# Weight splitting four units ahead with the remainder written over the raw weights, attention heads two and three steps apart, and fillers cut into single units

## The chip, the cores and the metric

The kernel runs on one core of one Trainium2 chip. The metric is device time in microseconds (us), the median of several executions of the whole program. The engines are TensorE (PE; PEld is its weight loads), VectorE (DVE), ScalarE (ACT), GpSimd (POOL) and SyncE (SP), which here issues the loads of weights.

## What is computed

Two blocks of two layers each on 256 tokens of width 1024, in float32. Cut to what the change touches:

```python
# first block, layer l
proj = rms_norm(x, ln_mix_pre[l]) @ w_in[l]           # 256 x 7.5k columns
y_mla = softmax attention of 8 heads over latents; y_conv = 31-tap convolution; y_ret = retention of 4 heads
x = x + rms_norm((gated sum of the three) @ w_out[l], ln_mix_post[l])
x = x + rms_norm((silu(h @ w_gate) * (h @ w_up)) @ w_down, ln_ffn_post[l])
# second block, layer l
mod = silu(c) @ w_ada[l] + b_ada[l]                    # shifts, scales and gates of the layer
q, k, v, iq, ik, iw, z, xbc, dt, ga, gm = split((rms_norm(x) * (1 + sc1) + sh1) @ w_in[l])
# attention: 16 heads of 64; each query keeps the 64 keys with the best index scores
o_attn = softmax((q k^T) / 8 over kept keys) @ v @ w_attn_o[l]
xbc = silu(causal 4-tap convolution of xbc)            # 24 tiles of 128 channels
o_ssm = norm(scan(xbc, dt) * silu(z)) @ w_ssm_o[l]
x = x + g1 * ((sigmoid(ga) * o_attn + sigmoid(gm) * o_ssm) @ w_out[l])
x = x + g2 * ((silu(gate) * val) @ w_down[l])          # gate, val = 3-tap convolution of h @ w_up[l]
```

## The kernel before

**Units of weights.** All large products go through one stream of 672 units. A unit is up to 128 x 1024 float32 numbers (512 KB): four k-tiles of 256 columns where the weights stand still in TensorE and the tokens move (a column unit, 24 matmuls of 256 columns), or two k-tiles of 512 columns where the tokens stand still (a token unit, 12 matmuls of 512). For each unit SP loads it into a ring `raw`; ACT rounds it to `w_hi` (`hi`, line 1190 and after, recorded at L1185); DVE (L1701) or POOL (L2400) writes the remainder `raw - w_hi` to `w_lo` (`lo`); PE multiplies with both parts (L629) and marks the unit used. POOL takes one unit in three, and one in two in the first block's gate and up products. `RAW, SPLIT = 5, 4`: five `raw` buffers, four of `w_hi` and four of `w_lo`. SP may load unit u when unit u-5 is split; `hi(u)` needs unit u landed and unit u-4 used. In its program each engine does `hi` or `lo` of unit u+3 where PE does unit u (`AHEAD = 3`).

**The order of the work** is written out once in `program`, and each engine runs the same outline with its own generators. `run` drains a stage; `weave(main, (filler, rate))` takes `rate` steps of a filler at each `yield` of the main stage. Linear stages serve as fillers under attention, retention, selection and the scan. A step of a filler is a group of columns (two column units) or half a group of tokens (two token units); ACT and DVE, in the same step in which they split the second unit, wait until PE has used it and then empty the bank. An engine works strictly in the order of its program: what waits holds up everything behind it.

**Attention of the second block** (16 heads a layer): PE makes scores of head i (4 matmuls), filler, turns the probabilities of head i-1 (3 transposes, L1082), multiplies head i-2 with v (4 matmuls), filler. DVE adds the mask and takes the maximum (L2249), waits for ACT's exponentials (L1188), takes the reciprocal (L2256); POOL scales the probabilities (L2575); ACT copies the turned ones out of bank 5 (`probT`). Under it run 12 groups of `xbc` (24 column units), with four-tap convolutions on DVE, and the chain of the time steps (`time_steps`).

**Latents of the first block**: `latent_squares`, a step of filler, `latent_norms`, a step of filler, `key_rope`, `queries`. **Modulation**: 48 steps of DVE a layer (two multiply-adds of 128x512 each, from a ring that POOL's queue loads with 512 KB each) are woven under `gate_up` and `w_down`.

## Time and profile before

| | |
|---|---|
| median of three runs | 2705.9 us (2704.77 to 2712.01) |
| the profiled execution's own time | 2710.6 us |
| its span, first to last instruction | 2708.8 us |
| mean granted TensorE clock | 0.954 |
| busy: PE, PEld, DVE, ACT, POOL | 91%, 76%, 66%, 48%, 36% |
| loaded from HBM | 408 MB, 151 GB/s over the span |

Durations below are of the profiled execution. PE's busy time covers matmuls at either of its two clocks (1.2 and 2.4 GHz; granted clock 0.50 and 1.00 in the rows); a wait of PE is listed with what ended it.

### The profile page before, as it was taken

The page shows a single profiled execution, that of the slowest core. Times are in us where ns is not written, and L with a number is a line of the kernel's source. Part 1 is how long each engine was busy: PE and PEld are TensorE (multiplying, and loading weights), DVE is VectorE, ACT ScalarE, POOL GpSimd, SP SyncE. Part 2 cuts the span into 40 slices and gives each one's busy share as a digit, 9 for nine tenths or more (in the row PEclk, how much of TensorE's full clock was granted, in tenths as well). Part 3 has the DMA queues.
Part 4 walks back from the last instruction along what each step waited for, and adds up shares of the span by engine and source line. Part 5 has one row for each costly group of instructions (what it writes and reads, how often), then busy time and mean ns, then how long its engine had stood idle before and what let it go on. Part 6 is the DMA issues. An engine that isn't in the chain of part 4 may idle for free.

```text
span 2708.8 us, 34833 instructions
## 1 busy us (share of the span) xinstructions
PE 2469.4 (91%) x13652; PEld 2047.3 (76%) x13652; DVE 1776.8 (66%) x2678; ACT 1297.4 (48%) x2040; POOL 981.6 (36%) x638
## 2 busy tenths in 40 slices
PE   6999899998998899999878989999998878999998
PEld 5777778876787678787667668898786766677997
DVE  4677679845876699635666565786437664666783
ACT  5455454454464544343345354565432444554663
POOL 1342446422422466333223443233233232532332
PEclk9999999998999999999888899999998988999999
DMA  5344469852354499644323235455542332244554
GB/s 179 98 121 147 163 234 331 288 152 90 109 165 153 125 333 334 217 129 125 93 86 94 80 107 156 140 158 177 160 141 85 105 91 86 77 135 150 167 158 138
DMA packets 270883, 411.77 MB, mean 152 GB/s; under 512 B 12736, under 2 KB 156224, under 8 KB 270400
## 3 DMA queue, kind: packets, MB, share of 16 engines
q1 hardware_dynamic: 256192, 356.07, 42.7%
q0 software_dynamic: 14528, 53.48, 5.5%
q8 instruction: 108, 1.77, 0.3%
q14 instruction: 55, 0.45, 0.1%
HBM read 408.45 MB, written 1.05 MB: 151 GB/s over the span
## 4 chain that ended last, share of the span: by engine, by line
PE 49%; DVE 29%; ACT 12%; issue 7%; POOL 2%; DMA 1%; DVEq 0%; SPq 0%; ACTq 0%; POOLq 0%
PE bank L629 49%; DVE arena L1726 6%; ACT w_hi L1185 5%; DVE w_lo L1701 5%; DVE tmp L1726 4%; DVE prob L1726 3%; DVE tmp L1718 2%; DVE probT L1726 2%; DVE arena L1718 2%; ACT prob L1188 1%; POOL arena L2415 1%; ACT L1187 1%; ACT arena L1187 1%; ACT arena_r L1187 1%; POOL w_lo L2400 1%
## 5 line engine op out<-in xcount | busy, mean ns | idle before, releaser
L629 PE MATMUL bank<-w_hi,arena_r 128*128 128x512 f32 (+1 forms) x3264 | 1046.4, 397 | 40.4 <-DVE w_lo L1701 12.0
L1185 ACT ACTIVATE w_hi<-raw 128x1024 fp32r<-128x1024 f32 (+1 forms) x672 | 692.2, 1050 | 609.6 <-PE bank L629 588.0
L1701 DVE TENSOR_TENSOR w_lo<-raw,w_hi 128x1024 fp32r<-128x1024 f32 (+1 forms) x432 | 617.5, 1442 | 555.4 <-ACT w_hi L1185 553.2
L2400 POOL TENSOR_TENSOR w_lo<-raw,w_hi 128x1024 fp32r<-128x1024 f32 (+2 forms) x240 | 592.0, 2467 | 825.1 <-ACT w_hi L1185 824.0
L629 PE MATMUL bank<-arena_r,w_hi 128*128 128x256 f32 x4288 | 807.4, 290 | 21.2 <-POOL w_lo L2400 10.3
L629 PEld LDWEIGHTS bank<-w_hi,arena_r 128*128 128x128 f32 x3264 | 622.5, 192 | 182.7 <-DVE w_lo L1701 20.9
L629 PEld LDWEIGHTS bank<-arena_r,w_hi 128*128 128x128 f32 x4288 | 685.4, 196 | 52.0 <-issue 27.0
L629 PE MATMUL bank<-w_lo,arena_r 128*128 128x512 f32 (+1 forms) x1632 | 639.4, 392 | 0.0
L629 PE MATMUL bank<-arena_r,w_lo 128*128 128x256 f32 x2144 | 614.8, 287 | 0.0
L629 PEld LDWEIGHTS bank<-arena_r,w_lo 128*128 128x128 f32 x2144 | 420.6, 196 | 0.0
L629 PEld LDWEIGHTS bank<-w_lo,arena_r 128*128 128x128 f32 x1632 | 314.1, 192 | 61.3
L2415 POOL TENSOR_TENSOR arena_r<-tmp,arena_r 128x512 fp32r<-128x512 f32 x46 | 59.8, 1306 | 212.1 <-ACT arena_r L1185 212.1
L1185 ACT ACTIVATE arena<-bank 128x512 f32<-128x512 f32 (+2 forms) x100 | 58.7, 592 | 128.0 <-PE bank L629 128.0
L1726 DVE SCALAR_TENSOR_TENSOR arena<-arena,vec 128x241 f32<-128x241 f32 (+14 forms) x240 | 118.9, 557 | 0.0
L2575 POOL TENSOR_SCALAR prob<-prob,stat 128x128 f32<-128x128 f32 x64 | 48.2, 766 | 189.6 <-DVE stat L2256 189.6
L2517 POOL DMA_DIRECT2D arena<-in_w_ada x96 | 69.6, 725 | 89.7 <-DVE probT L1726 48.2
L1726 DVE SCALAR_TENSOR_TENSOR probT<-arena,cact,probT 128x512 f32<-128x512 f32 x84 | 98.5, 1172 | 3.6
L1187 ACT ACTIVATE prob<-prob 128x384 f32<-128x384 f32 (+1 forms) x94 | 52.4, 558 | 96.2 <-DVE prob L1723 75.7
L1726 DVE SCALAR_TENSOR_TENSOR prob<-arena,cact,prob 128x512 f32<-128x512 f32 x84 | 96.0, 1142 | 3.8
L1185 ACT ACTIVATE arena_r<-tmp 128x512 fp32r<-128x512 f32 x46 | 29.1, 632 | 141.3 <-DVE tmp L1718 84.4
L2415 POOL TENSOR_TENSOR prob<-prob,arena 128x384 f32<-128x384 f32 x64 | 63.7, 999 | 77.4 <-ACT prob L1187 77.0
L1188 ACT ACTIVATE prob<-prob,stat 128x128 f32<-128x128 f32 x64 | 28.6, 447 | 129.3 <-DVE stat L1722 129.3
(184 smaller groups left out, 2455.7 us busy)
## 6 DMA issues: line engine op xcount, KB each, us to landing
raw<-in_w_in SPq DMA_DIRECT2D x284, 512.0 KB, 3.8
raw<-in_w_up SPq DMA_DIRECT2D x132, 512.0 KB, 4.6
arena<-in_w_ada POOLq DMA_DIRECT2D x96, 512.0 KB, 6.6
raw<-in_w_down SPq DMA_DIRECT2D x88, 512.0 KB, 4.7
raw<-in_w_gate SPq DMA_DIRECT2D x44, 512.0 KB, 5.5
raw<-in_w_out SPq DMA_DIRECT2D x32, 512.0 KB, 4.4
raw<-in_w_so SPq DMA_DIRECT2D x32, 512.0 KB, 4.3
raw<-in_w_ro SPq DMA_DIRECT2D x16, 512.0 KB, 4.0
```

Source lines behind the costliest of these rows:

```text
L629: return e.matmul(out, lhsT, rhs, start=start, stop=stop, skip_group_check=skip)
L1185: return e.activation(out, in_, func, scale=scale)
L1187: return e.activation(out, in_, func, bias=bias, scale=scale)
L1188: return e.activation(out, in_, func, bias=bias, scale=scale, accum_out=acc)
L1701: e.tensor_tensor(w_lo[u % SPLIT][:, 0:n * width], raw[u % RAW][:, 0:n * width], h.bitcast(F32), ALU.subtract).then_inc(*up("lo_by_vector" ...
L1718: return e.tensor_tensor(out, a, b, op).then_inc(*up(sem, *event))
L1726: return e.scalar_tensor_tensor(out, a, s, b, op0, op1).then_inc(*up(sem, *event))
L2400: e.tensor_tensor(w_lo[u % SPLIT][:, 0:n * width], raw[u % RAW][:, 0:n * width], h.bitcast(F32), ALU.subtract).then_inc(*up("lo_by_gpsimd" ...
L2415: return e.tensor_tensor(out, a, b, op).then_inc(*up(sem, *event))
L2517: e.dma_start(mod_ring[m % 6].rearrange("p (t n) -> p t n", t=2), w[k0 * P:(k0 + 2) * P, b * 512:b * 512 + 512].rearrange("(t p) n -> p t ...
L2575: e.tensor_scalar(p[:, t, 0:n], p[:, t, 0:n], st[:, 6 + t:7 + t], None, ALU.mult).then_inc(*up("po_attention", "attention prob", l, h))
```

## The change

`RAW, SPLIT` become 8 and 5, so `AHEAD` becomes 4: hi and lo of unit u+4 stand where PE does unit u. `w_lo` has no memory of its own: `w_lo[i]` lies on `raw[i]`, and the remainder is written over the raw weights. The memory stays at 13 unit buffers. SP loads unit u when unit u-8 is used by PE, no longer when an earlier one is split. Linear stages yield after every unit; all rates are adapted so that the mean share of filler stays the same, and `some(filler, 2)` stands where `next(filler)` stood. On ACT and DVE the emptying of a column group moves from the step of its last unit to the filler's next step. In attention the turning is two and the product with v three steps behind the scores; the reciprocal and POOL's scaling come one step later; ACT's copy of head i-3 precedes the exponentials of head i. Two waits are added for memory that now could be overwritten early: PE's `gate_rows` waits for "mixed split", ACT's `conv_norm` for "ret o".

```diff
-RAW, SPLIT = 5, 4
+RAW, SPLIT = 8, 5
...
+def some(steps, n):
+    for _ in range(n):
+        next(steps, None)
...
         run(stage("latent_squares", l))
-        next(filler)
+        some(filler, 2)
         run(stage("latent_norms", l))
...
-        weave(stage("mla", l), (filler, 0.55), (conv, 0.9), (decay, 0.6))
+        weave(stage("mla", l), (filler, 1.1), (conv, 0.9), (decay, 0.6))
...
-        weave(stage("retention", l), (filler, 1.4), (conv, 0.9))
-        weave(filler, (conv, 2.0))
+        weave(stage("retention", l), (filler, 2.8), (conv, 0.9))
+        weave(filler, (conv, 1.0))
...
-        weave(stage("gate_up", l), (modulation, 1.7))
-        weave(stage("linear", l, "w_down"), (modulation, 3.0))
+        weave(stage("gate_up", l), (modulation, 0.85))
+        weave(stage("linear", l, "w_down"), (modulation, 0.6))
...
-        weave(stage("attention", l), (filler, 0.4), (steps, 0.4))
+        weave(stage("attention", l), (filler, 0.8), (steps, 0.4))
...
-        w_lo = [sb(f"w_lo{i}", [P, UNIT], F32R) for i in range(SPLIT)]
+        w_lo = [nc.alloc_sbuf_tensor_at(f"w_lo{i}", [P, UNIT], F32R, offset=raw_at + 4 * UNIT * i) for i in range(RAW)]
...
                 if u >= RAW:
-                    q.wait_ge(*at("split", u - RAW))
+                    q.wait_ge(*at("unit used", u - RAW))
...   # tensor, attention
-                for i in range(AH + 2):
+                for i in range(AH + 3):
...
-                    if 1 <= i <= AH:
-                        h = i - 1
+                    if 2 <= i < AH + 2:
+                        h = i - 2
                         q.wait_ge(*(at("attention probT", l, h - 1) if h else at("head scaled", l, 7)))
...
-                    if i >= 2:
-                        h = i - 2
+                    if i >= 3:
+                        h = i - 3
...   # scalar and vector, groups (gpsimd alike)
                     for u in L.units(i):
                         ahead(u)
+                        yield None
                     if wait:
                         q.wait_ge(*at("unit used", L.last(i)))
                     yield i, L.first_slot + i, bank_at(L.first_slot + i)
...   # vector, attention
+                    if 1 <= i <= AH:
+                        h = i - 1
+                        st = stat[h % 4]
+                        q.wait_ge(*at("attention exp", l, h))
+                        e.reciprocal(st[:, 6:8], st[:, 4:6]).then_inc(*up("ve_attention", "attention recip", l, h))
                     if i < AH:
...
                         ts("ve_attention", ("attention max", l, h), st[:, 2:4], st[:, 0:2], -scale, None, ALU.mult, None)
-                        q.wait_ge(*at("attention exp", l, h))
-                        e.reciprocal(st[:, 6:8], st[:, 4:6]).then_inc(*up("ve_attention", "attention recip", l, h))
```

## Rows read from the trace of the kernel before

**Rows 1.** Page, parts 1 and the head: busy us (share) xinstructions.

```profile
span 2708.8 us, 34833 instructions
PE 2469.4 (91%) x13652; PEld 2047.3 (76%) x13652; DVE 1776.8 (66%) x2678; ACT 1297.4 (48%) x2040; POOL 981.6 (36%) x638
```

**Rows 2.** Waits of PE, whole span: total us, times, longest us.

```profile
PE bank L1082 <- POOL prob L2575: 33.6, 12, 8.3
...
PE bank L629 <- POOL w_lo L2400: 19.3, 11, 3.0
PE bank L1082 <- ACT probT L1185: 17.8, 6, 5.2
...
PE bank L629 <- DVE w_lo L1701: 14.4, 14, 3.4
PE bank L895 <- POOL prob L2470: 13.2, 4, 4.7
```

**Rows 3.** Windows: attention of layer 0, a calm filler pair, a calm head.

```profile
1338.27:1477.20 138.93, 109.24 (x706) 92.48 (x705) 91.26 (x209) 62.51 (x161) 42.20 (x38) 0.87 0.32 91
1449.36:1455.31 5.95, 5.95 (x50) 5.82 (x49) 2.75 (x11) 3.59 (x9) 2.48 (x3) 1.00 0.31 103
1455.31:1457.43 2.12, 2.12 (x12) 1.29 (x12) 2.12 (x1) 1.51 (x3) 1.38 (x1) 1.00 0.00 0
```

**Rows 4.** Groups by line, DVE, attention of layer 0 (1338.27 to 1477.20).

```profile
L1701 DVE TENSOR_TENSOR w_lo<-raw,w_hi 128x1024 fp32r<-128x1024 f32 x15 | 25.7, 1725 | 16.3 <-ACT w_hi L1185 16.3
...
L2256 DVE RECIPROCAL stat<-stat 128x2 f32<-128x2 f32 x15 | 2.5, 166 | 15.8 <-ACT prob L1188 15.8
```

**Rows 5.** Timeline, the end of that stage: the way of head 15.

```profile
1466.05 4.32 DVE L1726 SCALAR_TENSOR_TENSOR arena<-tmp,vec,arena 128x255 f32<-128x255 f32 x6 [0.76 <-ACT arena L1187]
...
1471.28 0.40 ACT L1188 ACTIVATE prob<-prob,stat 128x128 f32<-128x128 f32 x1 [4.91 <-DVE stat L1722]
...
1472.56 1.51 POOL L2575 TENSOR_SCALAR prob<-prob,stat 128x128 f32<-128x128 f32 x2 [5.07 <-DVE stat L2256]
...
1474.21 0.87 PE L1082 MATMUL bank<-con,prob 128*128 128x128 f32 x3 [8.30 <-POOL prob L2575]
```

**Rows 6.** Second block's gate and up products, layer 0: PE's waits, then two timelines.

```profile
PE bank L629 <- POOL w_lo L2400: 7.4, 4, 2.1
...
1773.82 2.36 POOL L2400 TENSOR_TENSOR w_lo<-raw,w_hi 128x1024 fp32r<-128x1024 f32 x1
...
1776.24 0.50 PE L629 MATMUL bank<-arena_r,w_hi 128*128 128x256 f32 x2 [1.77 <-POOL w_lo L2400]
```

**Rows 7.** Windows: a low-clock spell, the same stage without, a stream of token units.

```profile
1815.60:1819.00 3.40, 3.40 (x18) 3.40 (x17) 3.32 (x3) 0.85 (x2) 2.38 (x1) 0.50 0.89 275
...
1823.00:1826.40 3.40, 3.40 (x31) 3.40 (x30) 1.75 (x2) 2.92 (x5) 1.30 (x1) 1.00 0.70 242
...
1880.00:1900.00 20.00, 20.00 (x90) 16.57 (x89) 8.57 (x10) 7.73 (x8) 4.80 (x2) 1.00 0.74 232
```

**Rows 8.** Timelines of ACT, DVE, PE at the latents, layer 0.

```profile
47.73 0.60 ACT L1187 ACTIVATE arena<-bank 128x512 f32<-128x512 f32 x1 [0.46 <-PE bank L629]
...
49.65 0.84 ACT L1187 ACTIVATE tmp<-bank,eps_col 128x256 f32<-128x256 f32 x2
...
50.15 1.75 DVE L1919 RECIPROCAL tmp<-tmp 128x256 f32<-128x256 f32 x1 [7.30 <-ACT tmp L1187]
...
57.78 1.22 PE L629 MATMUL bank<-con 128*128 128x512 f32 x1 [3.79 <-DVE tmp L1718]
```

**Rows 9.** Loads into `raw`, 390 to 520 us, where modulation is loaded too.

```profile
DMA to landing us min/median/max: 4.2/6.3/11.5
```

**Rows 10.** `w_lo` on DVE, whole span (ns min/median/max); one such beside POOL's.

```profile
L1701 DVE TENSOR_TENSOR w_lo<-raw,w_hi x432: 615/1226/3450, 18.7 to 2691.8; 128x1024 fp32r<-128x1024 f32 x143, 128x512 fp32r<-128x512 f32 x1
...
1385.73 2.41 POOL L2400 TENSOR_TENSOR w_lo<-raw,w_hi 128x1024 fp32r<-128x1024 f32 x1
1385.90 3.32 DVE L1701 TENSOR_TENSOR w_lo<-raw,w_hi 128x1024 fp32r<-128x1024 f32 x1 [1.73 <-ACT w_hi L1185]
```

More of the change, by code:

```diff
@@ L272, in program @@
         iq = stage("linear", l, "iq")
-        next(iq)
+        some(iq, 2)
         run(stage("head_rstd", l))
@@ L277, in program @@
         run(stage("linear", l, "ik"))
-        next(filler)
+        some(filler, 2)
         run(stage("index_key", l))
-        next(filler)
+        some(filler, 2)
         run(stage("index_query", l))
         heads = stage("norm_heads", l)
-        weave(stage("select", l), (heads, 1.0), (filler, 1.0))
+        weave(stage("select", l), (heads, 1.0), (filler, 2.0))
         run(heads)
@@ L294, in program @@
             next(silu, None)
-            next(z, None)
+            some(z, 2)
         run(silu)
@@ L300, in program @@
         filler = stage("linear", l, "ga")
-        weave(stage("scan", l), (filler, 0.15))
+        weave(stage("scan", l), (filler, 0.3))
         run(filler)
@@ L1314, in linear_tokens @@
                             product_hi(l, 5)
+                    if not whole:
                         yield
@@ L1350, in linear @@
                 elsewhere = ("conv_a", "dt")
-                for i, g, ps in groups(l, name, name not in elsewhere):
+                for step in groups(l, name, name not in elsewhere):
+                    if step is None:
+                        yield
+                        continue
+                    i, g, ps = step
                     pair = ps[:, :, :]
@@ L1562, in attention @@
                 nk, scale = [P, S], HD ** -0.5
-                for i in range(AH + 2):
+                for i in range(AH + 3):
+                    if i >= 3:
+                        h = i - 3
+                        q.wait_ge(*at("attention turned", l, h))
+                        if h > 1:
+                            q.wait_ge(*at("attention out", l, h - 2))
+                        pt = probT[h % 2]
+                        act(pt[:, 0, :], banks[5][:, 0, :], ACT.Copy)
+                        act(pt[:, 1, P:S], banks[5][:, 1, P:S], ACT.Copy).then_inc(
+                            *up("ac_attention", "attention probT", l, h))
                     if i < AH:
@@ L1866, in linear_tokens @@
                             product_lo(l, 5)
+                    if not whole:
                         yield
@@ L2411, in groups @@
                         ahead(u)
+                        yield None
                     yield i
```

115 lines of the change are left out of this document (59 added, 56 removed).

## The prediction

> **What bounds the kernel now.** Start with the page. PE is busy 91% of the span [rows 1], so nearly all of the kernel is TensorE's work, and 2708.8 - 2469.4 = 239 us are idle. The change removes no instruction and adds none: it can only shorten idle time and the stretches at the low clock that follow it. The list of PE's waits says where they lie [rows 2]: 33.6 + 17.8 = 51.4 us ahead of the turning of attention's probabilities (L1082), 19.3 + 14.4 = 33.7 us ahead of units whose remainder is late, 13.2 us in the first block's attention (L895). Most of the rest stands at norms, at the start and in selection, in orders of work that stay. Next the windows of the second block's attention [rows 3]: 138.9 us in layer 0 (138.9 in layer 1). A calm pair of filler units takes 5.95 us there and a calm head 2.12, so its 12 pairs and 16 heads need 71.4 + 33.9 = 105.3 us at the full clock. The stage is 33.6 us longer: 138.93 - 109.24 = 29.7 idle, and 3.9 because the granted clock is 0.87 on average (level 0.50 in parts of it). That is the largest place, twice.
>
> **Attention's distances (A).** The timeline of head 15 shows what PE waits for [rows 5]. DVE is in the convolution of a filler group (4.32 us, to 1470.37) although the scores are long made; then mask and maximum, exponentials from 1471.28, POOL from 1472.56 for 1.51, and PE turns at 1474.21 after 8.30 idle: 3.84 us of chain behind 4.3 of somebody else's work. Now a head is turned two steps after its scores, not one. A step of PE is 105.3 / 16 = 6.6 us, so there are 13.2. The chain gets longer, because the reciprocal now stands behind DVE's helping of filler: 3.84 + 4.32 + one remainder of 1.23 [rows 10] = 9.4, under 13.2. At the end of the stage PE has two units (5.95) and the turning and products of two heads (under 4.2) between scores and turning of head 15: 6 to 10 us against 9.4, so 0 to 3.4 are left of the 8.3. DVE also stops standing still: 15.8 us before reciprocals and 16.3 before remainders [rows 4]. ACT's copy of head i-3 goes ahead of the exponentials and waits for a turning made a step earlier. I do not take the whole 33.6: DVE was busy 91.3 us and would have to fit that into 105.3, at 87% and in strict order. I leave 3.4 for the end and 5.2 for DVE: **25 a layer, 50 in all**. Bounds: 11 in all, if DVE and POOL take turns throughout (first rival), to 64.
>
> **One more unit ahead (B).** In the second block's gate and up products PE has waits like the one at 1776.24: POOL finished the remainder at 1776.18, behind the rounding that ACT made late, and PE had stood 1.77 us; 7.4 us of this kind in four waits in this stage [rows 6]. Now hi and lo of a unit are due a unit earlier in every program, and have its time as a reserve: 20 / 90 x 12 = 2.67 us for a token unit [rows 7], 5.95 / 2 = 2.97 for a column unit [rows 3]. The 25 waits are at most 3.4 us [rows 2]; a long one leaves 0.7. The 3.4 ones stand at the start of `w_down`, where three modulation steps used to stand in a row on DVE; these are now 0.6 after each unit (and 38 instead of 41 under `gate_up`: 44 yields x 0.85 against 24 x 1.7, each with 0.99 at the start). I leave 2 for long ones and 3 at the start of the gate and up products, where units themselves land late: 33.7 - 5 = 28.7. After such waits the clock is low: 18 matmuls in 3.40 us at 0.50 where the same stage makes 31 at 1.00 [rows 7], a cost of 13 x 3.40 / 31 = 1.4. Six spells follow these waits, at 518.6, 1088.6, 1815.6, 1853.2, 2590.5 and 2648.5, the last twice as long: 7 x 1.4 = 10. **Together 39.** Bounds: 20, if half of the waits are shortage and not lateness, to 44.
>
> **Emptying a step later (C).** At the latents ACT must wait for PE's second filler unit, copies its result from 47.73 and computes the roots only from 49.65; DVE idled 7.30 us for them, and PE then stands 3.79 us for the rotated key [rows 8]; the same 3.8 in layer 1. After the change ACT needs only the first of these units, 2.97 us earlier, rounds the next (1.06) and takes the root: at about 47.73 - 2.97 + 1.06 = 45.8, and DVE some 3.8 us earlier. Both waits go (7.6), and two low spells (1.4 each) shrink: **9**, bounds 0 to 12.
>
> **Fillers of one unit (D).** In the first block's attention the distances stay; only the filler stands more evenly. Of 13.2 us [rows 2] I take **3**, bounds 0 and 13.
>
> **What costs nothing, and what covers it.** SP now waits until unit u-8 is used, and `hi(u)` until u-5 is: three units, 8.0 us, are left for a load that lands in 6.3 (median) where modulation loads compete [rows 9]. The slowest, 11.5, comes 3.5 late, and then rounding and remainder (1.06, and up to 3.45 [rows 10]) have the four units that PE still holds, 10.7 us. Nothing but the next loads stands behind SP's wait; nothing is moved past the w_ada loads in POOL's queue. If that cover were gone, each late load would cost its lateness. Writing the remainder over its own input is the same instruction; I cost it at nothing. `gate_rows` waits for a split that DVE made four units earlier, `conv_norm` for a remainder that POOL makes at the end of retention; behind the first stand PE's `w_out2` products, behind the second only ACT's scaling of the convolution: nothing. A bank is emptied one filler step later, and PE comes back to a bank after two more column groups, 4 x 2.97 = 11.9 us: nothing (third rival). Fewer gaps also mean that DVE and POOL meet more often; I put **4** back for the streams outside attention.
>
> **Sum.** 50 + 39 + 9 + 3 - 4 = 97 us. 2710.6 - 97 = 2613.6 for an execution like the profiled one. That one was 4.7 us above the median of the three runs, so the forecast is **2609 us**, 3.6% faster. Differences under 0.3%, about 8 us, can't be told from no change.
>
> **Rivals.** *First: DVE and POOL take turns.* One remainder on DVE took 3.32 us instead of 1.23; POOL's ran from 1385.73 to 1388.14, DVE ended 1.08 us after it [rows 10]. If every POOL instruction of the stage held DVE up like that, DVE's 91.3 and POOL's 42.2 us [rows 3] would stand one behind the other, 133.5 of the present 138.9: A would be 11, not 50, and the time 2648; with half of B lost for the same reason, 2667. For it: a mean of 1725 ns for remainders in this stage against a median of 1226 everywhere [rows 4, 10]. Against it: DVE's 91.3 contain such holds already, and 2.12 us of a calm head pass with DVE busy throughout and POOL for 1.38 of them. The Trainium skill ("SBUF — State Buffer", section on the two separate sides) speaks for this rival: a DVE operation with two SBUF inputs and a GpSimd operation share a port pair under an exclusive lock, and the second one waits for the whole instruction. By that rule, taken to its end, the sum is the 2648; the row at 1385.90 agrees with it.
>
> *Second: the waits move and nothing is won.* If the turning then waits for something else of the same length, or the split streams are short of an engine, the time stays within 8 us of 2706. Against it: ACT is busy 48%, POOL 36% [rows 1], and each chain above was late, not full.
>
> *Third, slower: banks.* Emptying one step later keeps a bank from PE. It decides where ACT's or DVE's emptying falls more than 11.9 us behind PE's last matmul of a group; then each of some 58 column groups under a weave (12 and 17 a layer) makes PE wait. To undo 97 us it takes 1.7 us at each, a little under one head's 2.12; at one unit's delay (2.97) the time would be 2609 + 172 = 2781. Against it: no bank is named in the long waits [rows 2].
>
> **Chances.** Forecast, 2575 to 2640: 0.64. First rival, 2640 to 2690: 0.19. More than forecast (bounds 64, 44, 12 and 13: down to 2573 and a little under): 0.08. Second rival: 0.04. Third: 0.05. So faster 0.91, same 0.04, slower 0.05. The range of 8 in 10 takes the forecast and most of the first rival: 2572 to 2667.
>
> **What would show it.** Attention's two stages end after about 114 us each, with 8 or 9 us of idle PE; the lines L1082 behind POOL and ACT fall from 51 to under 15 us, and DVE no longer idles before reciprocals. The waits for `w_lo` fall from 34 to about 5 us, and the six spells vanish. The 3.8 us at the latents are gone. Mean granted clock rises from 0.954 to about 0.97. SP's waits are then ended by PE, not by DVE and POOL. The prediction is wrong if attention stays above 130 us with PE waiting for POOL's scaling or for remainders (first rival), or if emptied banks appear as PE's long waits (third).

## The result and the profile after

The changed kernel takes **2678.7 us** (median of four runs, 2676.5 to 2680.2) against 2709.0 of the kernel before on the same chip: a ratio of 0.9888, with a 95% interval of 0.9868 to 0.9908. That is 30 us faster. The forecast was 2609, with a range from 2572 to 2667: the direction was right, the gain a third of the forecast.

The head of the page after; it answers to [rows 1].

```profile
span 2674.7 us, 34834 instructions
PE 2459.7 (92%) x13652; PEld 2045.5 (76%) x13652; DVE 1793.0 (67%) x2678; ACT 1285.2 (48%) x2036; POOL 978.9 (37%) x638
```

PE's idle time fell from 239 to 2674.7 - 2459.7 = 215 us; the mean granted clock rose from 0.954 to 0.960. PE's waits over the whole span (total us, times, longest us) show that much of the gain was paid for with new or longer waits:

```profile
...
PE bank L634 <- DVE arena L1741: 27.1, 10, 5.2
PE bank L634 <- DVE arena_r L1733: 23.6, 12, 5.8
PE bank L1087 <- ACT probT L1190: 18.3, 14, 3.0
PE bank L634 <- ACT arena L1192: 15.3, 6, 3.7
...
PE bank L706 <- DVE tmp L1733: 9.9, 2, 5.0
PE bank L634 <- DVE w_lo L1715: 9.3, 8, 3.6
PE bank L900 <- POOL prob L2497: 8.6, 6, 3.1
PE bank L1087 <- POOL prob L2602: 8.2, 2, 4.1
```

Against [rows 2] the turning of the second attention (L1082, now L1087) waits 26.5 us, not 51.4, but its wait for ACT's copies is as long as before (18.3 against 17.8). The waits for DVE's remainders fell from 14.4 to 9.3, those for POOL's 19.3 are gone from the list. The line `L706 <- DVE tmp L1733` is new: 5 us at the last turning in each layer's `gate_up`. The line `L634 <- ACT arena` stands under retention, where PE begins a group of `g1`, `w_o` or `g2` and ACT has yet to empty the bank; before it was shorter:

```profile
PE bank L629 <- ACT arena L1187: 10.3, 4, 3.1
```

The second attention of layer 0, from the first score of head 0 to the last product of head 15, took 145.80 us before and takes 130.29 now (the windows hold the same 758 matmuls; first before, then after; columns as in [rows 3], whose window begins at the scores of head 1).

```profile
1331.47:1477.27 145.80, 116.11 (x758) 98.88 (x757) 95.62 (x218) 66.50 (x168) 45.98 (x41) 0.87 0.33 94
```

```profile
1343.19:1473.48 130.29, 115.25 (x758) 97.65 (x757) 94.38 (x218) 66.07 (x168) 45.22 (x41) 0.92 0.37 106
```

**Where the time went, stage by stage.** The trace gives the time at which PE ends the last unit of each product; the differences of these times, both layers together, are in the following table. The first column is the kernel before (us), the others are differences from it. `ring`, `distances` and `ring+units` are the parts of the change that are run alone below.

```
                               before    after    ring  distances  ring+units
cq to conv_a (latents)          173.6     -6.3    -1.7    +1.6       -3.9
rq to rg (first attention)      208.0     +7.0    +4.7    +0.1       +6.0
g0 to g2                        200.2     -7.9   -12.6    -2.6       -8.0
w_ro, w_pw                       84.3    +18.8    +1.6    +0.0      +17.9
gate0 to w_down                 429.0     -4.9   +10.2    -0.1       -5.0
z_b, dt (selection)             125.8    +10.7   +10.7    -0.1       +9.4
xbc, z_a (second attention)     326.8    -29.2    -0.7    -7.1      -22.2
ga (scan)                       127.5     -4.1    -8.6    -0.1       -4.0
w_ao to w_out2                  310.6    -14.7    -5.9    +0.0      -14.6
gate2 to w_down2                428.1     -4.4    -6.0    -0.2       -3.0
others                          290.2     +0.8    +2.1    +0.5       +2.3
sum                            2704.1    -34.2    -6.2    -8.0      -25.1
```

So 71.5 us are won and 37.3 lost. These are single profiled executions, and that of `ring` was the slowest of its twelve (2704.4 us); the medians below decide. The distances don't touch the first block, and yet their column differs there by up to 2.6 us: that much is scatter.

### The profile page after: what moved, and what is told of

Read it like the earlier page. It is cut to its first block, busy times and chain, and to the rows that moved or that the text cites. A ratio compares the mean times of both kernels' runs of the same rounds, so it can differ in the third digit from the quotient of the medians.

```text
span 2674.7 us, 34834 instructions
## 1 busy us (share of the span) xinstructions
PE 2459.7 (92%) x13652; PEld 2045.5 (76%) x13652; DVE 1793.0 (67%) x2678; ACT 1285.2 (48%) x2036; POOL 978.9 (37%) x638
## 4 chain that ended last, share of the span: by engine, by line
PE 44%; DVE 33%; ACT 12%; issue 7%; POOL 3%; DMA 1%; DVEq 0%; SPq 0%; ACTq 0%; POOLq 0%
PE bank L634 43%; DVE arena L1741 7%; DVE w_lo L1715 6%; ACT w_hi L1190 5%; DVE prob L1741 4%; DVE tmp L1741 3%; DVE tmp L1733 2%; DVE arena L1733 2%; DVE probT L1741 2%; POOL arena L2441 1%; ACT prob L1193 1%; ACT arena L1192 1%; POOL w_lo L2425 1%; ACT L1192 1%; ACT tmp L1190 1%
## 5 line engine op out<-in xcount | busy, mean ns | idle before, releaser
L634 PE MATMUL bank<-w_hi,arena_r 128*128 128x512 f32 (+1 forms) x3264 | 1049.0, 397 | 32.5 <-ACT arena L1192 15.3
L1715 DVE TENSOR_TENSOR w_lo<-raw,w_hi 128x1024 fp32r<-128x1024 f32 (+1 forms) x432 | 606.0, 1410 | 546.9 <-ACT w_hi L1190 544.3
L634 PE MATMUL bank<-arena_r,w_hi 128*128 128x256 f32 x4288 | 813.7, 292 | 16.1 <-ACT prob L1192 7.2
L634 PEld LDWEIGHTS bank<-w_hi,arena_r 128*128 128x128 f32 x3264 | 622.0, 192 | 175.1 <-ACT arena L1192 17.8
L634 PEld LDWEIGHTS bank<-arena_r,w_hi 128*128 128x128 f32 x4288 | 687.3, 197 | 52.5 <-issue 37.2
L634 PE MATMUL bank<-w_lo,arena_r 128*128 128x512 f32 (+1 forms) x1632 | 638.4, 391 | 0.0
L634 PE MATMUL bank<-arena_r,w_lo 128*128 128x256 f32 x2144 | 615.7, 287 | 0.0
L634 PEld LDWEIGHTS bank<-arena_r,w_lo 128*128 128x128 f32 x2144 | 421.4, 197 | 0.0
L634 PEld LDWEIGHTS bank<-w_lo,arena_r 128*128 128x128 f32 x1632 | 313.9, 192 | 59.9
L1741 DVE SCALAR_TENSOR_TENSOR arena<-arena,vec 128x241 f32<-128x241 f32 (+14 forms) x240 | 125.6, 585 | 0.0
L1741 DVE SCALAR_TENSOR_TENSOR arena<-tmp,vec,arena 128x255 f32<-128x255 f32 x144 | 94.8, 658 | 39.4 <-ACT arena L1192 35.1
L1741 DVE SCALAR_TENSOR_TENSOR probT<-arena,cact,probT 128x512 f32<-128x512 f32 x84 | 111.2, 1324 | 2.7
L1741 DVE SCALAR_TENSOR_TENSOR prob<-arena,cact,prob 128x512 f32<-128x512 f32 x84 | 107.7, 1282 | 2.3
```

Of the source, the lines that this page charges most:

```text
L634: return e.matmul(out, lhsT, rhs, start=start, stop=stop, skip_group_check=skip)
L1715: e.tensor_tensor(w_lo[u % RAW][:, 0:n * width], raw[u % RAW][:, 0:n * width], h.bitcast(F32), ALU.subtract).then_inc(*up("lo_by_vector", ...
L1741: return e.scalar_tensor_tensor(out, a, s, b, op0, op1).then_inc(*up(sem, *event))
```

## The experiments

All medians at once, each with its ratio to the kernel before on the same chip. None of these kernels leaves out work.

```
                         median us   ratio    95% interval
ring_alone                2698.2    0.9959   0.9945 to 0.9973
distances_alone           2703.7    0.9983   0.9969 to 0.9997
ring_and_units            2685.1    0.9915   0.9897 to 0.9933
copy_early                2686.3    0.9920   0.9902 to 0.9937
taps_split                2680.5    0.9884   0.9865 to 0.9903
taps_late                 2680.3    0.9890   0.9875 to 0.9905
conv_norm_later           2670.7    0.9850   0.9834 to 0.9866
modulation_spread         2663.5    0.9826   0.9809 to 0.9842
product_first             2650.9    0.9778   0.9762 to 0.9794
product_first_before      2686.5    0.9915   0.9902 to 0.9927
combined                  2630.6    0.9710   0.9696 to 0.9724
no_pool_remainders        2571.8    0.9492   0.9478 to 0.9506
before_no_pool            2603.8    0.9602   0.9584 to 0.9620
ring_units_no_pool        2569.5    0.9471   0.9451 to 0.9490
combined_no_pool          2563.8    0.9455   0.9437 to 0.9473
combined_no_pool_late     2570.9    0.9478   0.9460 to 0.9495
second_bank               2567.3    0.9468   0.9455 to 0.9481
second_bank_pairs         2560.8    0.9447   0.9435 to 0.9460
```

### The parts of the change alone

**Ring alone:** the kernel before with `RAW, SPLIT = 8, 5`, the remainder over its raw unit, and the waits that this needs.

> The kernel before with only the ring changed: eight raw buffers, five rounded ones, the remainder written over its raw unit, splitting four units ahead; fillers in halves of groups and attention's distances as before. Theory P (the forecast's: the 34 us of remainder waits were lateness, one unit of reserve removes most of them and the low-clock spells behind them): about 39 us faster, near 2670. Theory T (the trace of the changed kernel by stages: the reserve wins some 15 to 25 us at gate1, w_down, gate_up2 and w_so, and the 5 us lost at up5 in each layer come from the new modulation rates, which are not in this kernel): 2684 to 2694, up5 not longer than before. Theory S (the waits are shortage: the loops of ScalarE and VectorE are slower than TensorE, and any reserve is eaten once): 2700 to 2709, the waits only stand later.

2698.2, 12 us faster: between theory T and theory S. The stages show where: `g0 to g2` win 12.6 us, but `gate0 to w_down` get 10.2 longer and selection 10.7, and the 3.4 us wait at the start of `w_down` stands two units later, 3.6 us long. Of the 33.7 us of waits for remainders [rows 2] 22.5 stay (whole span):

```profile
PE bank L630 <- DVE w_lo L1705: 22.5, 14, 3.7
```

**Distances alone:** the kernel before with only the heads' loops changed.

> The kernel before with only attention's heads turned two steps and multiplied three steps after their scores; ring and fillers as before. Theory P (forecast): 50 us faster, near 2659, attention's stage 114 us. Theory T (the trace of the changed kernel: the single bank of the turned heads makes each turning wait for ScalarE's copy of the head before, which stands in ScalarE's order behind an exponential that waits for VectorE's maximum): 28 to 34 us faster, near 2678, TensorE's largest wait in the stage ended by ScalarE's probT copies. If the distances need fillers in units to pay (a column group in one step holds VectorE 5 us): under 15 us faster.

2703.7, 7 us faster where the forecast's term said 50. That is the last expectation's "under 15", but not its reason: with fillers in units the distances win no more (next run). PE's waits in this stage, layer 0 (columns as above), first before, then with the distances:

```profile
PE bank L1082 <- POOL prob L2575: 16.8, 6, 8.3
PE bank L1082 <- ACT probT L1185: 8.9, 3, 5.2
PE bank L629 <- DVE arena_r L1718: 4.0, 1, 4.0
```

```profile
PE bank L1082 <- ACT probT L1185: 17.9, 8, 4.4
PE bank L629 <- DVE arena_r L1718: 4.5, 2, 4.0
PE bank L1082 <- POOL prob L2578: 4.1, 1, 4.1
```

The wait for POOL's probabilities fell by 12.7 us, as the forecast said, and 9.0 of it stand again as a wait for ACT's copy of the head before, from the one bank of turned heads. DVE's own idle time moved in the same way, from the reciprocals to the remainders, for which ACT's rounding comes late (groups of DVE in the same stage, with the idle time before them at the end; before, then with the distances):

```profile
L1701 DVE TENSOR_TENSOR w_lo<-raw,w_hi 128x1024 fp32r<-128x1024 f32 x17 | 28.3, 1680 | 19.2 <-ACT w_hi L1185 19.2
...
L2256 DVE RECIPROCAL stat<-stat 128x2 f32<-128x2 f32 x16 | 2.7, 166 | 16.8 <-ACT prob L1188 16.8
```

```profile
L1701 DVE TENSOR_TENSOR w_lo<-raw,w_hi 128x1024 fp32r<-128x1024 f32 x17 | 24.1, 1439 | 28.6 <-ACT w_hi L1185 28.6
...
L2243 DVE RECIPROCAL stat<-stat 128x2 f32<-128x2 f32 x16 | 2.4, 152 | 3.2 <-ACT prob L1188 3.2
```

**Ring and units:** the changed kernel with the heads' loops of before.

> The changed kernel with attention's heads put back to one and two steps; the ring and the fillers in units stay. Theory P (forecast): B, C and D together 51 us faster than before, near 2658. Theory T (the trace of the changed kernel by stages: outside attention and z_a what is won and what is lost nearly cancel): 2700 to 2712, within 0.3 per cent of before; attention's two stages near their 139 us of before.

2685.1. In the table, the second attention wins 22 us by fillers in units without any distances; distances on top win 7 more there, and 6 in the median (the intervals overlap). Both theories were wrong here, since both had given attention's gain to the distances. The idle time of DVE that the units shorten is the one before the remainders, from 19.2 us to 7.2; that before the reciprocals stays (17.1):

```profile
L1715 DVE TENSOR_TENSOR w_lo<-raw,w_hi 128x1024 fp32r<-128x1024 f32 x17 | 25.2, 1482 | 7.2 <-ACT w_hi L1190 7.0
```

### Attention: what stands in the way of the distances

**Copy earlier:** ACT copies the turned head i-2 in the middle of its step i.

```diff
-                    if i >= 3:           # ahead of the exponentials of head i
-                        h = i - 3
+                    if 2 <= i < AH + 2:  # behind them and the first filler step
+                        h = i - 2
```

> The changed kernel, but ScalarE copies the turned head i-2 in the middle of its step i, ahead of its second filler step, not the head i-3 at the start of the step; nothing else. If the 18 us of turnings that wait for ScalarE's copy are a matter of ScalarE's order (the copy is ready to be made, and stands behind a rounding, an emptying and an exponential): they fall under 8 us and the kernel gets 8 to 15 us faster than the changed one, near 2666. Rival (VectorE is the bound of this stage, with 5 us of convolution taps ahead of each mask): TensorE then waits as long for POOL's probabilities or for scores' banks, and the time stays within 4 us of 2678.

2686.3, no gain over the changed kernel (8 us more in the median, and the intervals just overlap): waits for copies in the stage stay at 8.7 us. ACT's order alone is not it.

**The convolution's products in two threes, and all six one filler step later** (two kernels; the new order in VectorE's `linear`):

```diff
                     if step is None:
                         yield
+                        if late is not None:
+                            xbc_taps(late, 1)      # taps_late: all six
+                            late = None
                         continue
```

> The changed kernel, but VectorE makes the six convolution products of an xbc group in two threes, one in each of two filler steps, not all six in one. Theory T (5 us of products in a row make the next head's maximum late, the exponential behind it late, and ScalarE's copy of the turned head behind that): TensorE's waits for probT copies in attention fall from 8.7 us a layer to under 3, the tail's 4.1 under 3, and the time is 8 to 16 us below the changed kernel's 2678. Rival (VectorE has too little time in all in this stage, 93 of 130 us busy with holds by POOL): the waits only move, within 4 us of the changed kernel.

> The changed kernel, but VectorE makes all six convolution products of an xbc group one filler step later, behind the next unit's remainder, and in half of the groups behind the next head's maximum. Theory T (the loop of attention is exponential, emptying, products, next maximum, next exponential; ScalarE stands 5.7 us for VectorE's maximum, and VectorE then 2.5 us for ScalarE's emptying): the stage gets 5 to 9 us a layer shorter, 10 to 18 us below the changed kernel. Rival (not this loop but VectorE's load with POOL's holds): within 4 us of the changed kernel, as with the products in two threes.

2680.5 and 2680.3: no gain in either. Two lines of the first one's timelines, ACT's and DVE's, show what goes on instead:

```profile
1376.84 0.40 ACT L1193 ACTIVATE prob<-prob,stat 128x128 f32<-128x128 f32 x1 [5.74 <-DVE stat L1737]
```

```profile
1379.35 1.52 DVE L1741 SCALAR_TENSOR_TENSOR arena<-tmp,vec,arena 128x255 f32<-128x255 f32 x3 [2.54 <-ACT arena L1192]
```

ACT stands 5.74 us for DVE's maximum, and then DVE 2.54 for ACT's emptying, which is behind the exponentials: they hand the work to and fro. Cutting this at one place won nothing; my theory that the convolution's place sets the pace falls. The rival in both expectations, DVE's load in this stage, had forecast the same number, and these runs don't tell it from the to and fro.

### The second block's gate and up products: a loop, not lateness

In the changed kernel DVE makes the product of pair i-1 behind the convolution of gate i (2.03), ACT stands 4.58 us for it, and PE waits at 1789.76, two pairs later than the first wait in [rows 6]. Timelines of DVE, ACT and PE:

```profile
1782.49 2.03 DVE L1741 SCALAR_TENSOR_TENSOR prob<-tmp,vec,prob 128x255 f32<-128x255 f32 x4
1784.56 0.69 DVE L1733 TENSOR_TENSOR tmp<-tmp,prob 128x512 f32<-128x512 f32 x1
...
1798.14 0.69 DVE L1733 TENSOR_TENSOR tmp<-tmp,prob 128x512 f32<-128x512 f32 x1
```

```profile
1785.28 0.63 ACT L1190 ACTIVATE arena_r<-tmp 128x512 fp32r<-128x512 f32 x1 [4.58 <-DVE tmp L1733]
```

```profile
1789.76 0.47 PE L634 MATMUL bank<-arena_r,w_hi 128*128 128x256 f32 x2 [1.80 <-ACT prob L1192]
```

The edit, in the changed kernel and in the kernel before:

```diff
+                            if half == "gate2" and i:
+                                product(l, i - 1)
                             q.wait_ge(*at("fconv raw", l, n))
                             ...
-                            if half == "gate2" and i:
-                                product(l, i - 1)
```

> The changed kernel, but in the second block's gate and up products VectorE makes the product of pair i-1 ahead of the convolution of gate i, not behind it. Theory T (a loop of ScalarE and VectorE, 12.3 us for four units that take TensorE 11.5, in which ScalarE stands 4.6 to 5.9 us for VectorE's product, sets the pace; one more unit ahead only put off its first wait): ScalarE stands 2 us less in each pair, the loop is faster than TensorE, the waits in pairs 5 to 10 and at w_down2's start go, 5 to 9 us a layer, so near 2665. Rival (VectorE itself, held by POOL, is short): ScalarE waits elsewhere and the time stays within 4 us of the changed kernel.

> The kernel before (old ring, old fillers, old distances), but VectorE makes the product of pair i-1 ahead of the convolution of gate i. If the remainder waits of the second block's gate and up products are the pace of a loop of ScalarE and VectorE (theory T): they go without any unit more ahead; gate2 to w_down2, 213 and 215 us in the two layers before, come to 200 to 203 each, 20 to 26 us faster in all, near 2686. If they are lateness, as the forecast said, which needs the reserve of another unit: at most 4 us a layer, near 2703.

2650.9 and 2686.5: about 28 us and 24 us by swapping two steps of one engine, in either ring. The stages `gate2 to w_down2` lose 25 us in both. ACT's stand for the product shrinks to this (the changed kernel with the edit):

```profile
1778.06 0.63 ACT L1190 ACTIVATE arena_r<-tmp 128x512 fp32r<-128x512 f32 x1 [0.80 <-DVE tmp L1733]
```

In the kernel before, PE's waits for POOL's remainders from 1730 to 1900 us fall from four with 7.4 us [rows 6] to one:

```profile
PE bank L629 <- POOL w_lo L2400: 1.1, 1, 1.1
```

The waits that the forecast called late units were a pace. DVE's product comes every 12.2, 12.3 and 13.6 us in turn, 12.7 on average, in the kernel before as in the changed one, for four units that take PE 11.5; with the swap the average is 11.5. A unit more ahead puts the first wait off by two pairs and leaves their sum as it was: 8.3 us before and 8.7 after, for remainders and ACT's `prob`.

### Two edits that were costed at nothing

**The convolution's norm.** It is woven under `w_ro` at 0.5 a step, with 0.99 at the start, so it now begins after one unit, not two, and PE waits for DVE's convolution, then for POOL (timeline of PE in the changed kernel):

```profile
303.28 1.22 PE L634 MATMUL bank<-arena,con 128*128 128x256 f32 x2 [4.61 <-DVE arena L1741]
...
340.52 0.69 PE L706 MATMUL bank<-con,arena 128*128 128x128 f32 x2 [3.89 <-POOL arena L2441]
```

```diff
-        weave(stage("linear", l, "w_ro"), (stage("conv_norm", l), 0.5))
+        w_ro = stage("linear", l, "w_ro")
+        next(w_ro, None)
+        weave(w_ro, (stage("conv_norm", l), 0.5))
```

> The changed kernel, but the convolution's norm is begun after two units of w_ro, as before, not after one. Theory T (at one unit TensorE waits 4.6 us for the convolution's products, and everything behind is early for VectorE too): w_ro and w_pw, 9 to 10 us a layer longer than before in the changed kernel, give back 7 to 9 us a layer, 14 to 18 in all, near 2662. Rival (the products of the convolution end late because the last fillers of retention run later, so that a later start doesn't help): the wait moves to the second unit with the same end, within 4 us of the changed kernel.

2670.7, 8 us less: by stages 8.8 of the 18.8 lost at `w_ro` and `w_pw`, and 10.0 stay. In the kernels without POOL's remainders (below) the change loses 8.6 here, and with this edit 1.6: most of the 10.0 hangs on those remainders.

**The modulation's rates.**

```diff
-        weave(stage("gate_up", l), (modulation, 0.85))
-        weave(stage("linear", l, "w_down"), (modulation, 0.6))
+        weave(stage("gate_up", l), (modulation, 0.7))
+        weave(stage("linear", l, "w_down"), (modulation, 0.8))
```

> The changed kernel with the modulation at 0.7 step a unit under the first block's gate and up products and 0.8 under w_down, where it has 0.85 and 0.6. Theory T (VectorE is the bound under gate and up: 118 of 120 us busy, and its lateness is paid once, 5 us at the turning of the last product): the 6.8 us lost at up5 go, w_down stays within 2 us a layer, so 9 to 13 us faster than the changed kernel, near 2667. Rival (holds of VectorE by POOL's remainders set the lateness at up5 whatever the rate): up5 stays over 12 us and the time within 4 us of the changed kernel.

2663.5, 15 us less; `up5`, the last up product of a layer, goes from 14.3 and 14.5 us to 6.6 in both layers. DVE was the bound here: busy 118.21 of 120 us before the edit, 92.62 of 110 after it (windows, changed kernel, then this one):

```profile
390.00:510.00 120.00, 114.94 (x572) 96.75 (x571) 118.21 (x102) 50.21 (x58) 71.49 (x53) 1.00 0.93 323
```

```profile
390.00:500.00 110.00, 110.00 (x544) 92.95 (x544) 92.62 (x93) 48.05 (x54) 65.47 (x47) 1.00 0.92 310
```

**The three repairs together:**

> The changed kernel with three of the edits above: the convolution's norm after two units of w_ro, the modulation at 0.7 and 0.8, the product ahead of the gate's convolution. They lie in different stages, so if the gains are independent they add up: 4 to 5 + 4 to 4 + 8 + 8 + 13 + 12 by stages, 45 to 50 below the changed kernel's 2678, near 2630. If part of one is given back in the next stage: 2640 to 2650.

2630.6: they lie in different stages and add up.

### What POOL's remainders cost

Why was DVE so busy? Timelines of DVE, POOL and PE in the changed kernel:

```profile
499.23 0.75 DVE L1741 SCALAR_TENSOR_TENSOR prob<-arena,cact,prob 128x512 f32<-128x512 f32 x1
...
500.41 5.91 DVE L1741 SCALAR_TENSOR_TENSOR probT<-arena,cact,probT 128x512 f32<-128x512 f32 x1
```

```profile
500.28 0.72 POOL L2544 DMA_DIRECT2D arena<-in_w_ada  x1 [1.87 <-DVE prob L1741]
501.03 4.74 POOL L2425 TENSOR_TENSOR w_lo<-raw,w_hi 128x1024 fp32r<-128x1024 f32 x2
```

```profile
509.56 1.21 PE L706 MATMUL bank<-con,tmp 128*128 128x128 f32 x5 [4.96 <-DVE tmp L1733]
```

The same multiply-add takes DVE 0.75 us, and 5.91 where two remainders of POOL run beside it; it ends 0.55 us after them. I call this a hold. So I took POOL's remainders away:

```diff
-POOL_EVERY = 3
+POOL_EVERY = 1 << 20
...
-            every = 2 if u in ff_units else POOL_EVERY
+            every = POOL_EVERY
```

> The changed kernel with every remainder made by VectorE, none by POOL (240 of 2.46 us each less for POOL, 240 more for VectorE). Theory T (POOL's share relieves VectorE, holds are a minor cost): VectorE gets 24 us more work under each layer's gate and up products, where it is 98 per cent busy, and the kernel is 30 to 80 us slower than the changed one. First rival of the forecast (each remainder of POOL holds VectorE for as long as it runs, 2.4 us, so giving it to POOL costs VectorE more than the 1.22 us of making it): VectorE's instructions get shorter, up5 and attention lose their waits, and it is 10 to 30 us faster.

2571.8, 107 us below the changed kernel, by giving the busier engine 240 more instructions. Groups of DVE over the whole span (busy us, mean ns, idle before), changed kernel and this one:

```profile
L1715 DVE TENSOR_TENSOR w_lo<-raw,w_hi 128x1024 fp32r<-128x1024 f32 x426 | 600.0, 1416 | 531.2 <-ACT w_hi L1190 528.8
L1741 DVE SCALAR_TENSOR_TENSOR probT<-arena,cact,probT 128x512 f32<-128x512 f32 x84 | 111.2, 1324 | 2.7
...
L1733 DVE TENSOR_TENSOR tmp<-bank,arena 128x512 f32<-128x512 f32 x56 | 38.1, 685 | 42.7 <-PE bank L634 23.0 <-ACT tmp L1193 16.0 <-POOL arena L2441 3.6
```

```profile
L1715 DVE TENSOR_TENSOR w_lo<-raw,w_hi 128x1024 fp32r<-128x1024 f32 x660 | 821.8, 1260 | 489.1 <-ACT w_hi L1190 485.6
L1741 DVE SCALAR_TENSOR_TENSOR probT<-arena,cact,probT 128x512 f32<-128x512 f32 x84 | 62.9, 749 | 1.7
...
L1733 DVE TENSOR_TENSOR tmp<-bank,arena 128x512 f32<-128x512 f32 x56 | 37.8, 684 | 13.8 <-PE bank L634 11.6 <-ACT tmp L1193 2.1
```

The multiply-add with two inputs in SBUF falls from 1324 to 749 ns; the operation that takes one input from a PSUM bank stays (685 and 684). DVE as a whole is busy 1783.3 us with 240 remainders more, against 1793.0. The Trainium skill ("SBUF — State Buffer", section "SBUF: two separate sides") says that a GpSimd operation and a DVE operation with two SBUF inputs share a port pair under an exclusive lock, which the second waits out; the rows agree that one engine waits for the other, nearly in price too: 5.91 against 4.74 + 0.75 = 5.49. They don't show DVE as the second: its record begins 0.62 us ahead of POOL's remainders, while POOL was issuing a load (no run here shows the port itself). The 240 remainders would have added some 300 us to DVE (240 x 1.26), and it is 10 less busy: by this estimate holds had taken about 310 of its 1793 us. What else the edit brings, remainders that are ready sooner (1.26 us on DVE, 2.46 on POOL) and a freer POOL, is not told apart from the holds.

**Did the holds eat the change's gain?** The same edit in the kernel before:

> The kernel before with every remainder made by VectorE, none by POOL. The changed kernel came from 2678 to 2572 by this edit. If POOL's holds ate the change's gain (the forecast's terms were right in a kernel without them): before wins much less than the changed kernel by it, some 30 to 50 us, so 2660 to 2680, and the change is worth about 90 to 100 there. If the holds are a cost of their own, beside the change: before also wins about 107, near 2603, and the change is worth 30 there too. If holds and change cure the same waits: below 2590, the change worth under 20.

2603.8, 109 us below before. So the holds are a cost of their own: the change is worth 2603.8 - 2571.8 = 32 us without them (30 by the ratios, as the two ran on different chips), and 30 with them. The sum is alike, the stages are not: without holds the latents win 12.5 us, not 6.3, selection loses nothing, and the second attention wins 20.1, not 29.2. And the ring has little left to win: with the old ring and no remainder on POOL, PE's waits for remainders are

```profile
PE bank L629 <- DVE w_lo L1701: 2.0, 4, 0.6
```

in place of 33.7. The first rival of the forecast had the right mechanism, and B's waits go with POOL's remainders; the miss of the sum stays without them. DVE is as busy in these two kernels as with POOL's help, so what the distances are worth beside a less busy DVE stays open.

**Distances without holds:** ring and units, old distances, no remainders on POOL.

> The changed kernel with attention's heads one and two steps apart as before, and with no remainder on POOL. With POOL's remainders the distances were worth 6 us of the whole (2685 against 2678). If the holds kept them from paying: 2600 to 2620, 30 to 50 above the changed kernel without POOL's remainders, the difference in the attention stages. If the loop between VectorE and ScalarE (emptying, products, maximum, exponential) is the bound with or without holds: 2575 to 2585.

2569.5 against 2571.8 with the distances, and the intervals overlap: no gain of the distances can be seen then. The second attention's `xbc` and `z_a` are 19.2 us shorter than in the kernel before without holds, by the units, and 20.1 with the distances too.

**The repairs without holds, and the convolution later:**

> The three repairs (norm of the convolution after two units, modulation at 0.7 and 0.8, product first) and no remainder on POOL. The second block's gate and up products and up5 were already calm without POOL's remainders, so if these waits were the holds, product first and the modulation rates win nothing more: 2562 to 2568, by w_ro and w_pw alone. If each repair pays by itself: 2525 to 2540.

> The kernel of the run ahead of this one with the xbc convolution's products made one filler step later. With POOL's remainders this did nothing. If the holds were what filled the steps, the loop of exponential, emptying, products and maximum can now be cut: 6 to 12 us faster than without this edit. If the stage is bound otherwise: within 4 us of it.

2563.8: product first and the modulation rates win little now (`gate2 to w_down2` is 398.5 us with and without them, `gate0 to w_down` 4.0 less), the rest comes from `w_ro` and `w_pw` (+1.6 against before without holds, not +8.6). Without holds these loops were fast enough. The later convolution costs 7 us in the median (the intervals just overlap); it certainly wins nothing.

**A second bank, and pairs of units in the first attention:**

```diff
-                        q.wait_ge(*(at("attention probT", l, h - 1) if h else at("head scaled", l, 7)))
+                        q.wait_ge(*(at("dtT copied", l) if h == 7 else
+                                    at("attention probT", l, h - 2 if h > 7 else h - 1) if h else
+                                    at("head scaled", l, 7)))
...
-                                    done = e.transpose(banks[5][:, kt, t * P:(t + 1) * P],
+                                    done = e.transpose(banks[turned_in(h)][:, kt, t * P:(t + 1) * P],
...   # turned_in(h): 7 for odd heads from 7 on, else 5; ACT's copies read the same bank
-        weave(stage("attention", l), (filler, 0.8), (steps, 0.4))
+        weave(stage("attention", l), (filler, 0.8), (steps, 1.0))
```

The second kernel has this as well; `pairs` takes two steps of the filler at a time:

```diff
-        weave(stage("mla", l), (filler, 1.1), (conv, 0.9), (decay, 0.6))
+        weave(stage("mla", l), (pairs(filler), 0.55), (conv, 0.9), (decay, 0.6))
```

> The kernel with the three repairs and no remainder on POOL, in whose second attention the odd heads from 7 on are turned into a bank of their own (for that the time steps, which use that bank, are woven at 1.0, not 0.4, a filler step, to be done by then). If the single bank is what makes the turnings of heads 7 to 15 wait for ScalarE's copy of the head before: those waits, some 4 to 6 us a layer, go, and 8 to 12 us of the 2564. If it is the loop of ScalarE and VectorE, the copy is as late for the product of the same head: TensorE waits in its stead for probT at the product or for POOL's probabilities, within 4 us.

> The kernel of the run ahead of this one, whose first block's attention gets its fillers two units at a time again (0.55 a step). If the fillers in units lost the 5 us a layer in rq, rk and rv, since one unit, 2.9 us, and not two stands ahead of the last turnings (waits of 3.65 us there against 0.99): 4 to 6 us a layer come back, 8 to 12 in all against the run ahead. If the loss is of another origin (the stage begins earlier after the latents and only waits for the same end): within 4 us.

2567.3: not faster. PE's waits in the stage, layer 0, with one bank (combined_no_pool) and with two:

```profile
PE bank L1089 <- ACT probT L1192: 9.8, 6, 3.6
```

```profile
PE bank L1126 <- DVE side L2321: 7.9, 1, 7.9
PE bank L1103 <- POOL prob L2618: 3.6, 1, 3.6
PE bank L1103 <- ACT probT L1206: 2.8, 1, 2.8
PE bank L648 <- ACT probT L1206: 1.6, 1, 1.6
```

From head 7 on the turning no longer waits for a copy, but the time steps, which I had to move forward to free the bank, cost one wait of 7.9 us, and that pause may itself have given ACT and DVE the time to catch up. Whether two banks would make the distances pay stays open.

With pairs of units: 2560.8, the lowest median of this study, 6.5 us under the run ahead where 8 to 12 were expected. From `rq` to `rg` 3.7 and 4.0 us come back in the two layers. The last heads' turning (PE's timeline, with units, then with pairs):

```profile
150.21 0.55 PE L914 MATMUL bank<-con,prob 128*128 128x128 f32 x3 [3.65 <-POOL prob L2513]
```

```profile
148.46 0.55 PE L914 MATMUL bank<-con,prob 128*128 128x128 f32 x3 [1.77 <-POOL prob L2513]
```

## Why the prediction was wrong, step by step

- **A, the distances: 50 forecast, 7 measured alone (0.9983), 6 on top of the units (not clear of noise), none without holds. This is the step that failed.** The sentence "DVE would have to fit that into 105.3, at 87% and in strict order" saw the danger and priced it at 5.2 us. The chain of head 15 in [rows 5] was read as lateness that distance covers. In the run the wait for POOL fell as said (16.8 to 4.1 us a layer), and the wait for ACT's copy took its place (8.9 to 17.9). That wait was in [rows 2] already: PE may turn a head only when ACT has copied the one before out of bank 5. It is a wait for a bank, which distance does not cover, and the forecast took its 17.8 us in with the 51.4; "no bank is named in the long waits" misread the same row. Nor did DVE stop standing still: 13.6 us fewer before reciprocals, 9.4 more before remainders. Why the copy comes late stays open: an earlier place in ACT's order won nothing, and the second bank brought a wait of its own. The lower bound, 11 in all, was near, but the first rival had reached it by another way.
- **A's sum** gave the window of [rows 3] 12 pairs. It holds 22 units, so its calm need is 11 x 5.95 + 33.9 = 99.4 us, and of the 109.24 us busy about 10, not 3.9, go to the low clock (an estimate from these rows).
- **What did shorten attention was costed at nothing there:** fillers in units with the emptying a step later, 22 us in the two layers. Term C described this mechanism (ACT and DVE no longer wait, in the step in which PE makes the group's second unit, for that unit), but I applied it to the latents alone. DVE's shorter idle time before remainders fits it; that this is how the units win in attention is argued, not shown.
- **B, one more unit ahead: 39 forecast.** The ring alone won 12. Its bound "20, if half of the waits are shortage" was still too high, and lateness was the wrong reading: 22.5 of the 33.7 us stay with the ring, and without POOL's remainders 2.0 are left in the old ring. In the second block's gate and up products all of it was a pace, shown by product first in the kernel before. At `w_down` the three modulation steps in a row were cured by the rates (6.6 and 6.5 us), as the text said, but DVE paid it back at `up5` (6.8 and 7.0), where it was 98.5% busy.
- **C, the latents: 9 forecast; `conv_a` is 4.7 and 3.4 us shorter.** Near in size, in part by luck: the ring alone gives 2.9 and 2.1 of it, which I had not said. The 3.79 of [rows 8] shrank to 1.83; it did not vanish. The new order also spares ACT two of its table loads a layer there (`ACT_TABLE_LOAD`, 1.28 us each), which the working had left out.
- **D, the first attention: 3 forecast, 7.0 lost.** The turnings' waits fell, 13.2 to 8.6 us. But PE now waits for DVE to empty the bank of the heads' products, in layer 0 as shown here and another 2.29 us, where before such waits came to 0.2:

```profile
120.01 0.65 PE L634 MATMUL bank<-probT,arena 128*64 128x256 f32 x2 [2.75 <-DVE arena_r L1733]
```

With holds the ring alone loses 4.7 here. Without POOL's remainders these waits are gone and the change still loses 7.4; pairs bring 7.7 back, so there it is one unit in place of two ahead of the last turnings.

- **"Costs nothing":** `conv_norm` a unit earlier and what follows it cost 18.8, selection 10.7. The ring alone shows the latter too (10.7), and without POOL's remainders selection takes 123.0 us in the changed kernel and 123.2 in that of before: the loss hangs on the holds; how, I did not trace. Unforeseen gains were `w_ao` to `w_out2`, 14.7, of which the ring gives 5.9; I did not trace them.
- **What would show it:** SP's waits are ended by PE, as said (2377 us in 664 waits). Attention was to shorten by 25 us a layer and shortens by 15.5; the clock was to reach 0.97 and reached 0.960; six spells were to vanish, and spells of low clock still begin at 509.7, 1079.8, 1861.4, 2547.5 and 2619.2, behind the new waits.
- **Rivals.** Turns of DVE and POOL: real, and 107 us large, but as a standing cost. Waits that only move: true for most of A and much of B; it deserved far more than 0.04. Banks emptied later: real and small, 5.0 us more under retention (10.3 to 15.3), all of it with the units (8.6 with the ring alone).

## What to carry to other kernels

Ahead of buying distance or buffers for a wait, ask whether it comes once or in each round: if two engines hand work to and fro and the round is longer than the bottleneck's, reserve only puts off the first wait, and the swap of two instructions that shortens the round is worth more than the ring. A change of a yield's grain moves everything that is woven at that yield; list each such place and what must be ready there. And look at the longest instance of an instruction beside its shortest: where a helper engine stretches the instructions of the engine it helps, take the help away once and time it.

## What was not expected of the hardware

- Two remainders on POOL (4.74 us) held a DVE multiply-add of 0.75 us for 5.91. On average a remainder takes POOL 2.46 us, and DVE 1.26 where POOL makes none; making all 672 on DVE leaves DVE no busier (1783.3 against 1793.0 us) and the kernel 107 us faster. The Trainium skill's page "Perfetto Trace Analysis", section "Optimizing Scalar/DVE Operations", warns that offloading between these two might not help; here it hurt by 4%.
- The single-input `TENSOR_SCALAR` of 128x512 on DVE was stretched as well, from a mean of 0.48 to 1.03 us under `gate_up`; operations that read a PSUM bank were not.
